# Two transformer blocks on one core: another order of work in the first stage, and a search that is waited for three tiles later

### Which function is being tuned?

```python
# first block, first half (x: 256 x 1024)
hn = rms_norm(x, norm_mix_pre)
proj = hn @ w_in                          # 3600 columns
cv = short_conv3(proj[:, :2560])          # q, k, hv, hx1, hx2 (512 each)
v, o_gate = proj[:, 2560:3072], sigmoid(proj[:, 3072:3584])
h_m = (mlstm(q, k, v, gates) + mlstm_backwards(...)) * o_gate     # 4 heads of 128
y_m = group_rms(h_m, 4)
filt = hyena_filters(...)                 # three sine layers of 64, taps, window
z = hx1 * two_sided_fft_conv(hv, filt[0])
z = hx2 * two_sided_fft_conv(z, filt[1])
y_h = group_rms(z, 8)
x = x + rms_norm(concat(y_m, y_h) @ w_out)
# ... MLP; second block: attention and pooling ...
# retrieval layer: 16384 experts, 8 heads, top 16 of 2 x 128 keys, then top 16 of 256
act = gelu(h @ expert_u.T);  y = (gate * act) @ expert_v
```

### What does the change do?

The stage's first norm is computed behind tile 0 and not ahead of it, and the loads of the small constants are issued by GpSimd. Value and gate tiles lie between convolution tiles from step 1 on. The pieces of other work get new steps, mostly one a step, and some operands get buffers of their own. Half of the spectral product's additions go to GpSimd. Each head is gated and squared by itself. In the retrieval layer the search is waited for at tile 46, and the groups of gates follow 5 in 6 tiles in place of 4 in 5.

```diff
-U_BEFORE_EXP = 43
+U_BEFORE_EXP = 46
-MIX_TILES = ("conv", "conv", "conv", "conv", "value", "conv", "value", "conv", "value", "conv", "value", "conv",
-             "ogate", "conv", "ogate", "conv", "ogate", "conv", "ogate", "conv") + 8 * ("conv",)
+MIX_TILES = 4 * ("conv", "value") + 4 * ("conv", "ogate") + 12 * ("conv",)
-GROUP_AFTER = [U_BEFORE_HOT + 5 * g // 4 for g in range(N_GROUPS)]
+GROUP_AFTER = [U_BEFORE_HOT + 6 * g // 5 for g in range(N_GROUPS)]
...
+        taps_in = sb("taps_in", [2, TT, HALF], one)
...
 # TensorE: loop over steps
-        nc.tensor.wait_ge(const_loaded, 16)
-        nc.tensor.wait_ge(sumsq_ready, 1)
-        norm_sum(4)
+            if s == 0:
+                nc.tensor.wait_ge(const_loaded, 16)
+                nc.tensor.wait_ge(sumsq_ready, 1)
+                norm_sum(7)
...
+            if 7 <= s < 15:
+                make_taps(s - 7)
...
+            if s == 21:
                 nc.tensor.wait_ge(z_copied, 4)
+                inverse(0)
+                inverse(1)
+                nc.tensor.wait_ge(qk_silu, 1)
+                nc.tensor.wait_ge(spec_copied, 10)
+                head_scores(0)
+            if s == 22:
+                nc.tensor.wait_ge(z1_ready, TT)
                 forward(zx[:, 0, :, :], 0)
                 nc.tensor.wait_ge(ccol_ready, 1)
                 nc.tensor.wait_ge(guard_ready, 1)
                 forward(zx[:, 0, :, :], 1)
                 nc.tensor.wait_ge(ones_ready, 1)
                 head_products(0)
             if s == 23:
+                nc.tensor.wait_ge(hm_ready, 1)
+                head_scores(1)
+            if s == 24:
                 head_products(1)
             if s == 25:
                 nc.tensor.wait_ge(qk_silu, 2)
                 nc.tensor.wait_ge(hm_ready, 2)
                 head_scores(2)
                 nc.tensor.wait_ge(spec_multiplied, 2 * TT)
                 head_scores(3)
                 inverse(0)
+            if s == 26:
+                inverse(1)
                 head_products(2)
                 head_products(3)
...
 # ScalarE
-        nc.scalar.dma_start(gate_w[:, :, :], gate_w_d).then_inc(early_loaded, 16)
...
-        for n in range(2):
-            at = slice(n * RING, (n + 1) * RING)
-            act(scratch[:, at, :], xT[:, at, :], ACT.Square).then_inc(x_squared, 1)
         for c in range(DC):
             act(h_hi[:, c, :], xT[:, c, :], ACT.Identity, scale=col("norm_mix_pre", c)).then_inc(mix_h_rounded, 1)
         round_tile(0)
+        for n in range(2):
+            at = slice(n * RING, (n + 1) * RING)
+            act(scratch[:, at, :], xT[:, at, :], ACT.Square).then_inc(x_squared, 1)
+        round_tile(1)
...
+        def square_head(h):
+            nc.scalar.wait_ge(hm_ready, h + 1)
+            for t in range(TT):
+                act(spec_r[0][:, t, chunk(h)], hm[:, t, chunk(h)], ACT.Square, accum_out=head_sums[:, t, h:h + 1]).then_inc(head_squared, 1)
...
 # VectorE: h_lo and tile 0's remainder now ahead of the sums of squares
...
             tt(yr[:, f, :], re, k_r, ALU.mult)
+            tt(prod[:, f, :], im, k_i, ALU.mult).then_inc(spec_products, 1)
             tt(yi[:, f, :], re, k_i, ALU.mult)
-            tt(yr[:, f, :], yr[:, f, :], prod[:, f, :], ALU.subtract).then_inc(vector_chain, 1)
...
+            tt(gate2[:, f, :], im, k_n, ALU.mult).then_inc(spec_products, 1)
...
 # head_divide(h)
+            tt(hm[:, :, chunk(h)], hm[:, :, chunk(h)], og[:, :, chunk(h)], ALU.mult).then_inc(hm_ready, 1)
...
 # behind the loop
-        for t in range(TT):
-            tt(hm[:, t, :], hm[:, t, :], og[:, t, :], ALU.mult).then_inc(hm_gated, 1)
...
 # GpSimd: the loads, and half of the spectral product
+        for i in range(2 * TT):
+            f = i % TT
+            nc.gpsimd.wait_ge(spec_products, 2 * i + 1)
+            tt(yr[:, f, :], yr[:, f, :], prod[:, f, :], ALU.subtract)
+            nc.gpsimd.wait_ge(spec_products, 2 * i + 2)
+            tt(yi[:, f, :], yi[:, f, :], gate2[:, f, :], ALU.add).then_inc(spec_multiplied, 1)
```

More of the change, by code:

```diff
@@ L80 @@
 _at = 0
-for _name, _n in (("ident", P), ("ones", P), ("iota", P), ("eps", 1), ("zeros", HALF)):
+for _name, _n in (("ident", P), ("ones", P), ("iota", P), ("eps", 1)):
     CONST[_name] = _at
@@ L187, in build @@
         weights = sb("wts", [2, TT, 3 * P], one)
-        parts = sb("parts", [2, P], one)
     with ExitStack() as two:
@@ L311, in build @@
     mix_h_rounded, mix_h_rest, gate_w_rounded, gate_w_rest = (sem(n) for n in ("mix_h_rounded", "mix_h_rest", "gate_w_rounded", "gate_w_rest"))
-    conv_scaled, conv_mid, conv_right, conv_left = (sem("conv_" + n) for n in ("scaled", "mid", "right", "left"))
+    conv_scaled, conv_mid, conv_left = (sem("conv_" + n) for n in ("scaled", "mid", "left"))
     filt_summed, filt_read, filt_folded, filt_sin = (sem("filt_" + n) for n in ("summed", "read", "folded", "sin"))
@@ L320, in build @@
     z_turned, z_copied, forward_done = sem("z_turned"), sem("z_copied"), sem("forward_done")
-    spec_summed, spec_copied, spec_multiplied = sem("spec_summed"), sem("spec_copied"), sem("spec_multiplied")
+    spec_summed, spec_copied, spec_products, spec_multiplied = (sem("spec_" + n) for n in ("summed", "copied", "products", "multiplied"))
     back_done, z1_ready, z2_ready = sem("back_done"), sem("z1_ready"), sem("z2_ready")
@@ L379, in sync_program @@
         for j in range(N_ALL):
+            if j == 1:
+                nc.sync.wait_ge(x_loaded, 16)
             fetch(j)
@@ L502, in turn_columns @@
                         at = ((n * 2 + d) * TT + t) * M_HEADS
-                        step = nc.tensor.transpose(banks[5][:, at:at + M_HEADS], rows[name][0:M_HEADS, d, chunk(t)],
+                        step = nc.tensor.transpose(banks[3][:, at:at + M_HEADS], rows[name][0:M_HEADS, d, chunk(t)],
                                                    const[0:M_HEADS, CONST["ident"]:CONST["ident"] + M_HEADS])
@@ L575, in tensor_program @@
[L575 to L583, removed]
-                turn_z(0)
-            if s == 14:
-                make_taps(7)
+            if 7 <= s < 15:
+                make_taps(s - 7)
+            if s == 8:
+                nc.tensor.wait_ge(rows_copied_out, 2)
+                turn_z(0)
@@ new lines, in tensor_program @@
+            if s == 10:
+                nc.tensor.wait_ge(dft_loaded, 16)
+                nc.tensor.wait_ge(z_copied, 2)
+                forward(zx[:, 0, :, :], 0)
+            if s == 16:
+                nc.tensor.wait_ge(og_sigmoid, TT)
+                forward(zx[:, 0, :, :], 1)
+                nc.tensor.wait_ge(kernels_mixed, 2)
+                nc.tensor.wait_ge(taps_windowed, 8)
+                spectrum(0, 0)
+            if s == 17:
+                spectrum(0, 1)
+                spectrum(0, 2)
@@ L587, in tensor_program @@
+            if s == 18:
+                spectrum(0, 3)
+                spectrum(0, 4)
+            if s == 19:
+                nc.tensor.wait_ge(kernels_mixed, 4)
+                spectrum(1, 0)
+                spectrum(1, 1)
+                nc.tensor.wait_ge(spec_multiplied, 1)
                 turn_z(1)
-            if s == 15:
-                nc.tensor.wait_ge(taps_windowed, 7)
+            if s == 20:
+                for n in range(2, 5):
+                    spectrum(1, n)
+                nc.tensor.wait_ge(spec_multiplied, 2)
@@ L598, in tensor_program @@
                 nc.tensor.wait_ge(ccol_ready, 1)
                 nc.tensor.wait_ge(guard_ready, 1)
[L600 to L606, removed]
-                forward(zx[:, 0, :, :], 1)
[L608 to L622, removed]
+                forward(zx[:, 0, :, :], 1)
                 nc.tensor.wait_ge(ones_ready, 1)
@@ L960, in scalar_program @@
         nc.scalar.wait_ge(x_loaded, 16)
-        early, windows = CONST1["window"], CONST1["fwd_cos"]
-        nc.scalar.dma_start(gate_w[:, :, :], gate_w_d).then_inc(early_loaded, 16)
[L963 to L968, removed]
+        for c in range(DC):
+            act(h_hi[:, c, :], xT[:, c, :], ACT.Identity, scale=col("norm_mix_pre", c)).then_inc(mix_h_rounded, 1)
+        round_tile(0)
         for n in range(2):
@@ L971, in scalar_program @@
             act(scratch[:, at, :], xT[:, at, :], ACT.Square).then_inc(x_squared, 1)
-        for c in range(DC):
-            act(h_hi[:, c, :], xT[:, c, :], ACT.Identity, scale=col("norm_mix_pre", c)).then_inc(mix_h_rounded, 1)
-        round_tile(0)
+        round_tile(1)
         nc.scalar.wait_ge(norm_summed, 1)
-        root(4)
+        root(7)
         def conv_middle(n):
@@ L1008, in head_exps @@
                 act(w[:, 2 * P:3 * P], peaks[:, far:far + P], ACT.Exp, bias=ccol[:, at:at + 1]).then_inc(head_exp, 1)
+        def square_head(h):
+            nc.scalar.wait_ge(hm_ready, h + 1)
+            for t in range(TT):
+                act(spec_r[0][:, t, chunk(h)], hm[:, t, chunk(h)], ACT.Square, accum_out=head_sums[:, t, h:h + 1]).then_inc(head_squared, 1)
         for s in range(N_MIX):
```

(175 more changed lines are left out.)

67 lines of the change are left out of this document (19 added, 48 removed).

### What does the profiler show before the change?

The page is one execution under the profiler, slowest core; times in us unless marked ns, Lnnn a source line. Parts: engine busy times, 40 slices in busy tenths (PEclk is TensorE's granted clock), DMA queues, the critical chain, the costliest instruction groups (busy, mean ns, idle before and its releaser), DMA issues.

```text
span 1432.3 us, 24205 instructions
## 1 busy us (share of the span) xinstructions
PE 1354.5 (95%) x8988; PEld 1216.6 (85%) x8988; DVE 1006.8 (70%) x2028; ACT 834.8 (58%) x1865; POOL 211.2 (15%) x188
## 2 busy tenths in 40 slices
PE   4899979999998998999988999999999999999996
PEld 4666668999997887999988999999988888888885
DVE  4765756787786756479996777888866566666666
ACT  4635445875444445454447888888865555555554
POOL 0000001000000001079973222222200000000000
PEclk9999979999998989999998999999999999999998
DMA  6332115887994514545553444444455556656563
GB/s 231 121 101 74 59 34 183 280 286 262 332 317 189 172 45 138 188 141 174 178 174 105 147 148 148 147 148 148 148 176 179 180 186 190 191 186 186 188 190 119
DMA packets 68626, 243.04 MB, mean 170 GB/s; under 512 B 7740, under 2 KB 8060, under 8 KB 68060
## 3 DMA queue, kind: packets, MB, share of 16 engines
q1 hardware_dynamic: 67104, 235.44, 49.9%
q10 hardware_dynamic: 1068, 3.55, 0.7%
q0 software_dynamic: 336, 2.49, 0.5%
HBM read 240.40 MB, written 1.05 MB: 169 GB/s over the span
## 4 chain that ended last, share of the span: by engine, by line
PE 78%; DVE 16%; ACT 2%; issue 1%; DMA 1%; ACTq 0%; POOL 0%; DVEq 0%
PE bank L396 23%; PE bank L397 22%; PE bank L398 22%; PE bank L874 4%; DVE bank L1876 2%; DVE w_lo L1336 2%; PE bank L514 1%; DVE acts L1824 1%; PE bank L494 1%; PE bank L520 1%; DVE acts L1854 1%; ACT w_hi L945 1%; DMA ring<-in_tiles 1%; DVE bank L1880 1%; DVE slot L1884 1%
## 5 line engine op out<-in xcount | busy, mean ns | idle before, releaser
L1336 DVE TENSOR_TENSOR w_lo<-ring,w_hi 128x512 fp32r<-128x512 f32 x702 | 486.0, 731 | 191.9 <-ACT w_hi L945 178.7
L396 PE MATMUL bank<-h_hi,w_hi 128*128 128x256 f32 x1792 | 527.0, 294 | 27.5 <-POOL w_lo L2008 8.4
L397 PE MATMUL bank<-h_lo,w_hi 128*128 128x256 f32 x1792 | 512.1, 286 | 0.0
L398 PE MATMUL bank<-h_hi,w_lo 128*128 128x256 f32 x1792 | 511.7, 286 | 0.0
L945 ACT CAST w_hi<-ring 128x512 fp32r<-128x512 f32 x792 | 452.2, 617 | 62.1 <-PE bank L398 48.2
L396 PEld LDWEIGHTS bank<-h_hi,w_hi 128*128 128x128 f32 x1792 | 348.1, 194 | 41.6 <-issue 20.0
L397 PEld LDWEIGHTS bank<-h_lo,w_hi 128*128 128x128 f32 x1792 | 349.2, 195 | 1.3 <-issue 1.2
L398 PEld LDWEIGHTS bank<-h_hi,w_lo 128*128 128x128 f32 x1792 | 348.6, 195 | 0.0
L396 PE MATMUL bank<-w_hi,g_hi 128*128 128x512 f32 x512 | 203.1, 397 | 0.6 <-DVE w_lo L1336 0.4
L398 PE MATMUL bank<-w_hi,g_lo 128*128 128x512 f32 x512 | 202.5, 395 | 0.0
L397 PE MATMUL bank<-w_lo,g_hi 128*128 128x512 f32 x512 | 202.5, 395 | 0.0
(11 more groups left out here) (313 smaller groups left out, 1490.1 us busy)
## 6 DMA issues: line engine op xcount, KB each, us to landing
ring<-in_tiles SPq DMA_DIRECT2D x140, 512.0 KB, 3.9
ring<-in_experts_u SPq DMA_DIRECT2D x128, 512.0 KB, 3.5
ring<-in_experts_v SPq DMA_DIRECT2D x128, 512.0 KB, 4.2
ada_w<-in_w_ada SPq DMA_DIRECT2D x64, 384.0 KB, 4.6
att<-in_att POOLq DMA_DIRECT2D x1, 2048.0 KB, 10.2
const<-in_const ACTq DMA_DIRECT2D x1, 1280.0 KB, 13.2
xT<-in_x SPq DMA_DIRECT2D x1, 1024.0 KB, 6.3
const<-in_const ACTq DMA_DIRECT2D x2, 512.0 KB, 10.8
```

Of the source, the lines that this page charges most:

```text
L396: mm(out, weight[0], moving[0], start=start, stop=False, skip_group_check=skip)
L397: mm(out, weight[0], moving[1], start=False, stop=False, skip_group_check=skip)
L398: return mm(out, weight[1], moving[0], start=False, stop=stop, skip_group_check=skip)
L1336: tt(w_lo[:, j % 2, half(n)], ring[:, j % RING, half(n)], w_hi[:, j % 2, half(n)], ALU.subtract).then_inc(rest_by_vector, 1)
```

### What were the times without the change?

| | |
|---|---|
| median of 3 runs | 1431.21 us (1428.57 to 1431.5) |
| the profiled execution | 1433.62 us, span 1432.3 us |
| TensorE / VectorE / ScalarE / GpSimd busy | 95% / 70% / 58% / 15% |
| granted TensorE clock, whole span | 0.973 |
| TensorE, 0 to 20 us | 1.62 us busy |
| 150 to 180, 180 to 210 us: granted clock | 0.90, 0.76 |
| 300 to 400 us: matmuls, TensorE busy | 848, 100.00 us |
| 800 to 1000 us: matmuls; VectorE, ScalarE busy | 1698; 159.21, 176.85 us |

### Did it help?

Change in run time: +1.0%.

The changed kernel takes 1444.32 us (median of 4 runs, 1441.16 to 1445.15) against 1429.89 us for the kernel before on the same chip: 1.0105 times as long, 95% interval 1.007 to 1.0141. It is slower by about 14 us; 22 us less had been forecast. The profiled execution took 1444.13 us, its span is 1442.8 us, against 1432.3 us.

What follows compares the result with a forecast made beforehand. The prediction took the first stage (28 weight tiles until the product with w_out) and one later stall as what acts; 7 + 6 + 5 - 4 + 8 = 22 us less gave 1409 us, range 1398 to 1420.

Steps and rivals of the forecast that it cites:

- "4 us back": Steps 22 to 26: TensorE waits in the same step for VectorE's z1, head weights and divided heads, costing 4 us.
- The prediction's own way to the other side: Waits inside steps 22 to 26 cost 4 to 5 us each, plus two more effects: 1436 us; slower given chance 0.03.
- two more effects: GpSimd's slower additions hold up the inverse; more crowded gate groups make TensorE wait for ScalarE, 88% busy there.
- The start, "7 us, all on the path": First stage's beginning: loads from GpSimd, rounding and h_lo ahead of the squares, start tile 0 about 7 us earlier.
- Tiles 4 to 9, "6 us of the 8": Tiles 4 to 9, 25.5 us against about 17 needed: value tiles between convolution tiles get back 6 us.
- The end, "about 5 us": 186.08 us to the heads' transposes at 199.62 us: gating and squaring head by head takes out about 5 us.
- The search, "8 us": TensorE's 8.4 us wait at tile 43 for a weight remainder: three tiles of work cover it, saving 8 us.

### Why was the prediction wrong?

The main cause: in steps 22 to 25 of the first stage the change lets TensorE wait, right behind a tile, for results (z1, that is hx1 times the first convolution's result; divided heads; head weights) that VectorE makes in the same step behind conv_scale, the scaling of the tile's sums, which itself waits for that tile's end. With only those VectorE pieces put ahead of conv_scale the changed kernel fell from 1444.3 to 1425.3 us. That is 19 us, more than the whole slowdown of 14 us.

**The step that failed: "4 us back" for the waits in steps 22 to 26.** The prediction named the waits, but it guessed their size at 4 us in all and did not work it out from rows, and it had nothing for a slower clock behind them; the trace shows a loss of 20.9 us between the end of the first transforms back and the end of tile 27 (137 to 208 us). Two things were left out of that term.

- Each wait is a sum that the rows of before give: conv_scale and the two outer taps (186.08 to 187.33 us, 1.25 us), then the piece itself: a head's weights (to 188.39 us, 1.1 us), a head's division (to 190.29 us, 1.9 us), which the change lets the gating follow (0.4 us), or z1's two products (0.69 us each). From VectorE's timeline of the kernel before:

```profile
186.08 0.42 DVE L1372 TENSOR_TENSOR square<-bank,rstd 128x256 f32<-128x256 f32 x1 [7.41 <-PE bank L398]
...
187.33 0.42 DVE L1468 SCALAR_TENSOR_TENSOR wts<-bank,wts 128x256 f32<-128x256 f32 x1
...
188.39 0.22 DVE L1480 SCALAR_TENSOR_TENSOR dens<-bank,guard 128x2 f32<-128x2 f32 x2
...
190.29 0.47 DVE L1364 SCALAR_TENSOR_TENSOR cv<-square,cols,cv 128x255 f32<-128x255 f32 x1
```

  That makes about 2.6 us for z1, 2.3 us for the weights and 3.6 us for each divided head. Measured were 2.6, 2.5, and 3.8 and 3.9 us: 12.8 us in all. Nothing covers them, because TensorE's program is in order and its next tile stands behind the wait.
- Behind these waits TensorE ran for a while at the lower of its two clocks, 1.2 in place of 2.4 GHz: behind the last of them the granted clock of 182 to 190 us was 0.50. Four score matmuls took 2.00 in place of 0.86 us, the sixteen of z1's transform 8.74 in place of 6.87 us; the granted clock of the stretch was 0.81. With 92 needless matmuls put into the waits, and nothing made earlier, the clock of the stretch rose to 0.95 and the kernel took 1430.8 us, 13.5 us less; in the profiled execution it was 10.6 us less, 9.2 us of them in the stretch. With VectorE's work first the stretch shrank by 19.5 us: TensorE was busy 10.0 us less for the same 249 matmuls (58.53 to 48.58 us), which is the clock, and idle 9.6 us less, which is the waits (those for z1 and the two heads, 10.3 us, went; that for the weights grew by 0.7 us).

Not all of the low clock in this stretch hangs on these waits. The eight matmuls of a transform back in step 25 took 6.49 us in the changed kernel, in place of 3.43 us at the full clock; but they took 6.37 us in the kernel before, 5.30 us with the waits filled, and 5.33 us with VectorE's work first, where TensorE had not waited for 10 us. So this fall of the clock is for the most part no loss of the change, and why it comes there stays open.

The Trainium skill, "TensorE: Matmul & The Clock Gate", "What's actually happening", states that the clock has these two levels and falls when the engine idles. The trace agrees for the two levels and for the four waits; the fall in step 25, with VectorE's work first, came without an idle time that the trace shows. The page's section "Wait — 56ns, not 53.3ns?" gives N / 1.2 GHz from matmul to matmul at the lower level, by which 256 columns would take 213 ns (an estimate from that figure); the trace has 0.21 us there, and 0.12 us at the upper level.

The prediction's own way to the other side put these waits at 4 to 5 us each and came to 1436 us with two more effects. The waits were shorter (2.5 to 3.9 us) and the clock behind them made up for it. The two effects did not show: no wait of TensorE in the first stage names GpSimd, whose additions also stayed where they were when the loss went, and the gate groups are told under the search below.

**The start, "7 us, all on the path".** Tile 0 did begin 6.5 us earlier. Alone, on the kernel before, the new start brought 2.5 us (interval 0.3 to 6.6 us); in its trace tile 0 starts 5.8 us earlier, tile 3 ends 4.3 us earlier and w_out begins 4.4 us earlier. The step that failed is "all on the path": 1.5 us went back in tiles 0 to 3, where TensorE was busy for 18.6 of 18.7 us (before, for all of 17.3 us). The norm's product now stands between tiles 0 and 1 in TensorE's order (0.5 us; before, TensorE had nothing else to do then), and all 24 matmuls of tile 0 came 0.21 us apart, where before the last four came 0.12 us apart (0.4 us); the other 0.6 us lie in tile 1 and the gap behind it. From tile 3 on nothing more was lost.

**Tiles 4 to 9, "6 us of the 8".** Nothing came of it. The order of before has value tiles at 4, 6 and 8 already, and the new one has them at 5 and 7 and a gate tile at 9: three of the six either way, so there was no convolution work to take off these tiles. What paces the stretch is the chain of the three sine layers of the filters, each a matmul, seven VectorE operations and a ScalarE sine: in the changed kernel it stands on the chain of waits from 25.48 us (step 2) to the first taps at 51.62 us, 26.1 us for five tiles, where before it took 25.5 us for six. That the sine chain is the cause is read from the traces; no run changed it.

**The end, "about 5 us".** From tile 27 to w_out the time did fall, from 17.6 to 14.9 us. But before, 4.8 us of TensorE's work (a transform and a head's product) ran in that time while VectorE finished; the change put it ahead of tile 27, and TensorE now idles 7.1 us there. Putting the transform back cut that wait to 3.6 us and still brought no time (1425.7 against 1425.3 us), since it had covered another wait of 2.4 us for weights of the same step.

**The search, "8 us".** Right: alone on the kernel before it brought 7.0 us (ratio 0.9948). TensorE's wait fell from 8.4 to 2.8 us, and the clock behind it stayed at 1.00 in place of 0.94. The more crowded gate groups cost nothing that shows: 799.55 to 919.55 us hold 1021 matmuls, the same 120 us before hold 1020.

By the runs, then: -7 us for the search, -2.5 us for the start, +19 us for the waits and their clock, together +9.5 us. The 5 us that are left to +14.4 us were not run by themselves, and with intervals of 3 to 4 us either way for each of these runs they are not clear of noise. The traces close without them: -4.4 us for the start, +0.9 us for the new order of tiles (a lead of 3.4 us at the end of the first transforms back, once the work that was put behind it is counted, against 4.35 us with the new start alone), +20.9 us in the stretch, +2.1 us for the work moved out of the stage's end (4.8 - 2.7 us), and -9.0 us behind the first stage, together +10.5 us, which is the difference of the two profiled executions.

### What carries over to other kernels?

When work for an in-order engine is moved to an earlier place, write down for each new wait what its producer must do between the last thing that it waits for and the result; if that begins with this engine's own tile, the sum is a bare stall. Put such pieces ahead of the producer's wait for the tile, so that they run while the tile does. Price a stall on TensorE together with the slower matmuls behind it: here they cost about as much again as the waits (10.0 us beside 9.6 us).

### What did the runs show of the hardware?

Behind each of the four waits, of 2.5 to 3.9 us, TensorE went on at the lower clock for part of the next matmuls: behind the 2.6 us for z1 they took 8.74 in place of 6.87 us. 92 needless matmuls in the waits bought 13.5 us by the medians, 10.6 us by the profiled executions.

All eight additions of the spectral product went to GpSimd, not half of them: there they take 1.26 to 1.30 us each when undisturbed, on VectorE they took 0.68 and 0.69 us. They slowed VectorE where they met an instruction with both inputs in SBUF. In the timelines of the changed kernel (VectorE, then GpSimd), two remainders of a tile take 2.49 us, the longest single one 1.77 us, where 0.68 us is usual, while GpSimd's addition runs beside them and itself takes 1.75 us:

```profile
174.45 2.49 DVE L1326 TENSOR_TENSOR w_lo<-ring,w_hi 128x512 fp32r<-128x512 f32 x2
```

```profile
174.65 1.75 POOL L1986 TENSOR_TENSOR taps_in<-taps_in,mixT 128x512 f32<-128x512 f32 x1
```

The Trainium skill, "SBUF — State Buffer", "Who interferes with whom", says that a VectorE instruction with two inputs in SBUF and a GpSimd instruction that reads SBUF hold a shared port in turn, one blocked for the whole of the other. The lengths here agree with that: the addition is longer by about 0.5 us and the second remainder by 1.1 us, while VectorE's products that read one input from a bank kept 0.68 us beside GpSimd (163.00 us). No run took the additions back to VectorE.
